# Hybrid attention and recurrent encoder layer with experts: recurrent blocks interleaved with the q, k, v projections, attention with E as the stationary operand

### Which function is being tuned?

```python
xn = rmsnorm(x, g_mix); proj = xn @ w_in            # x (16, 2048, 1024), w_in (1024, 7168)
q, k, v, x_lru, y_lru, gate_a, gate_r = split(proj)  # each (16, 2048, 1024)
# attention: 8 heads, per head 2 maps of 64 dimensions, v of 128 dimensions
q, k = rmsnorm(q, g_q), rmsnorm(k, g_k)              # over the 64 dimensions
p = softmax(q @ k.T / 8 + rel_bias[bucket(key - query)])   # bias is constant from a distance of 91 positions on
o = rmsnorm((p[map 0] - lam * p[map 1]) @ v, g_subln) * 0.8
# recurrent block, 8 channel blocks of 128
xc = depthwise_conv4(x_lru) + conv_b
for each direction: r, i = sigmoid(xc @ W_r + b_r), sigmoid(xc @ W_i + b_i)
    a = exp(-8 * r * softplus(-lambda)); h = scan(a, sqrt(1 - a * a) * i * xc)
lru = (h_fwd + h_bwd) * gelu(y_lru)
h = x + (sigmoid(gate_a) * (o @ w_pa) + sigmoid(gate_r) * (lru @ w_pl)) @ w_out
# experts: router softmax, each of 16 experts takes its top 256 tokens of a sequence, SwiGLU, residual
```

### What was edited?

The stages `norm`, `lru` and `att` of a sequence now follow each other without a fence, ordered by single semaphores. `norm` works on four tiles at a time with 8 input buffers. In the recurrent stage the engines work on different blocks at once (convolution of block c + 1 during block c, buffers doubled), and the q, k, v projections of all heads are done there, written to DRAM and read again per head. The two sigmoids of a direction are computed as tanh, the GeLU with one activation function, and a squared on GpSimd. In attention E is the stationary operand and V, with a 129th column of ones, the moving one, so that the sum over keys is a column of the result; the matmuls of a map's scores read 64 partitions; the bias matmuls cover only the columns in which the bias is not constant. In `post` the weights of the first blocks are loaded during attention, and projection, transposes and router work on three different tiles at once.

```diff
--- before.py
+++ after.py
+    q_scr = nc.dram_tensor("q_scr", [NSEQ, NH, 128, S], BF16).ap()
+    k_scr = nc.dram_tensor("k_scr", [NSEQ, NH, 128, S], BF16).ap()
+    v_scr = nc.dram_tensor("v_scr", [NSEQ, 128, 16, D], BF16).ap()
+    lru_scr = nc.dram_tensor("lru_scr", [NSEQ, 8, 128, S], BF16).ap()
...
+        def pool_lru_first(s):
+            load_w(d_wx, wx, 3072, 256, (s, 0))
+            load_w(d_wy, wy, 4096, 256, (s, 0))
+            load_w(d_wq, wq, 0, 256, (s, 0))
+            load_w(d_wk, wk, 1024, 256, (s, 0))
+            load_w(d_wv, wv, 2048, 512, (s, 0))
...
+        xb = [at(R1 + 32768 + 4096 * i, f"xb{i}", [128, D], F32) for i in range(8)]
...
+        NE_RING = 5
+        Eb = [at(R3 + 32832 + 2048 * i, f"E{i}", [128, 1024], BF16) for i in range(NE_RING)]
...
+        def pool_hsum(s, c):
+            G.wait_ge(DVc, ("scan", s, c, 1))
+            G.e.tensor_tensor(out=mm[0][:], in0=mm[0][:], in1=mm[1][:], op=ALU.add).then_inc(POc.sem, POc.up(("hsum", s, c)))
...
+                for dr in range(2):
+                    G.wait_ge(ACc, ("a", s, c, dr))
+                    if c > 0:
+                        if dr == 0:
+                            G.wait_ge(DVc, ("lru", s, c - 1))
+                        else:
+                            G.wait_ge(POc, ("hsum", s, c - 1))
+                    G.e.tensor_tensor(out=mm[dr][:], in0=ra[dr][:], in1=ra[dr][:], op=ALU.mult).then_inc(
+                        POc.sem, POc.up(("a2", s, c, dr)))
...
+        def pe_lru(s):
...
+            for c in range(8):
+                gate(c, 0)
+                gate(c, 1)
+                if c < 7:
+                    x_proj(s, c + 1, 0)
+                gate(c, 2)
+                if c < 7:
+                    x_proj(s, c + 1, 1)
+                gate(c, 3)
+                y_proj(c, 0)
+                gate(c, 4)
+                y_proj(c, 1)
+                for j in (5, 6, 7):
+                    gate(c, j)
+                for p in range(4):
+                    qk_proj(c, p)
+                    v_proj(c, p)
+                    blk(c, p)
+
...
+            def tanh(c, j):
+                dr, gt, half = j // 4, j // 2 % 2, j % 2
+                A.wait_ge(PEc, ("g", s, c, j))
+                if c > 0:
+                    A.wait_ge(DVc, ("scan", s, c - 1, dr))
+                A.e.activation(out=(ra, ib)[gt][dr][:, half * 1024:(half + 1) * 1024], in_=spair[j % 2][:], func=AF.Tanh,
+                               scale=0.5, bias=hb[:, gt, dr, c:c + 1]).then_inc(ACc.sem, ACc.up(("t", s, c, j)))
+
+            def gelu(c, h):
+                A.wait_ge(PEc, ("y", s, c, h))
+                if c > 0:
+                    A.wait_ge(DVc, ("lru", s, c - 1))
+                A.e.activation(out=gel[:, h * 1024:(h + 1) * 1024], in_=spair[2][:], func=AF.Gelu_apprx_tanh).then_inc(
+                    ACc.sem, ACc.up(("gelu", s, c, h)))
+
+            def decay(c, dr):
+                A.wait_ge(ACc, ("t", s, c, dr * 4 + 1))
+                A.e.activation(out=ra[dr][:], in_=ra[dr][:], func=AF.Exp, scale=nl2[:, dr, c:c + 1],
+                               bias=nl2[:, dr, c:c + 1]).then_inc(ACc.sem, ACc.up(("a", s, c, dr)))
+
+            def mult(c, dr):
+                A.wait_ge(POc, ("a2", s, c, dr))
+                A.e.activation(out=mm[dr][:], in_=mm[dr][:], func=AF.Ln, scale=-1.0, bias=one_c[:, 0:1]).then_inc(
+                    ACc.sem, ACc.up(("l", s, c, dr)))
+                A.wait_ge(ACc, ("l", s, c, dr))
+                A.e.activation(out=mm[dr][:], in_=mm[dr][:], func=AF.Exp, scale=0.5).then_inc(
+                    ACc.sem, ACc.up(("mult", s, c, dr)))
+
...
+            for c in range(8):
+                for j in range(4):
+                    tanh(c, j)
+                gelu(c, 0)
+                tanh(c, 4)
+                gelu(c, 1)
+                for j in (5, 6, 7):
+                    tanh(c, j)
+                decay(c, 0)
+                square(c, 0)
+                decay(c, 1)
+                rstd(c, 0)
+                mult(c, 0)
+                square(c, 1)
+                rstd(c, 1)
+                mult(c, 1)
+                square(c, 2)
+                rstd(c, 2)
+                square(c, 3)
+                rstd(c, 3)
...
+        def dve_lru(s):
+            def ix(c, dr):
+                V.wait_ge(ACc, ("t", s, c, dr * 4 + 3))
+                V.wait_ge(DVc, ("conv", s, c, 3))
+                V.e.scalar_tensor_tensor(out=ib[dr][:], in0=ib[dr][:], scalar=1.0, in1=xc[c % 2][:], op0=ALU.add,
+                                         op1=ALU.mult).then_inc(DVc.sem, DVc.up(("ix", s, c, dr)))
...
+            def b(c, dr):
+                V.wait_ge(DVc, ("ix", s, c, dr))
+                V.wait_ge(ACc, ("mult", s, c, dr))
+                V.e.scalar_tensor_tensor(out=ib[dr][:], in0=ib[dr][:], scalar=0.5, in1=mm[dr][:], op0=ALU.mult,
+                                         op1=ALU.mult).then_inc(DVc.sem, DVc.up(("b", s, c, dr)))
+
+            def scan(c, dr):
+                V.wait_ge(DVc, ("b", s, c, dr))
+                o = slice(None, None, -1 if dr else 1)
+                V.e.tensor_tensor_scan(out=mm[dr][:, o], data0=ra[dr][:, o], data1=ib[dr][:, o], initial=0.0,
+                                       op0=ALU.mult, op1=ALU.add).then_inc(DVc.sem, DVc.up(("scan", s, c, dr)))
+
+            dve_xev(s, 0, 0)
+            dve_xev(s, 0, 1)
+            dve_conv(s, 0)
             for c in range(8):
+                if c < 7:
+                    dve_xev(s, c + 1, 0)
+                if c > 0:
+                    dve_lru_out(s, c - 1)
+                ix(c, 0)
+                if c < 7:
+                    dve_xev(s, c + 1, 1)
+                    dve_conv(s, c + 1)
+                else:
+                    dve_strip(s, 0)
+                ix(c, 1)
+                vcp(c, 0)
+                qk(c, 0)
+                b(c, 0)
+                vcp(c, 1)
+                scan(c, 0)
+                qk(c, 1)
+                vcp(c, 2)
+                b(c, 1)
+                qk(c, 2)
+                vcp(c, 3)
+                qk(c, 3)
+                scan(c, 1)
+            dve_lru_out(s, 7)
...
+                Y.e.dma_start(out=q_scr[s, c], in_=qst[c % 2][:]).then_inc(d_qs[c % 2].sem, d_qs[c % 2].up((s, c), 16))
...
+        def key_tiles(qc):
+
+            near = [kc for kc in range(16) if -128 <= kc * 128 - qc * 512 <= 512]
+            wide = [kc for kc in near if 0 <= kc * 128 - qc * 512 <= 384]
+            far = [kc for kc in range(16) if kc not in near]
+            return far[:1] + wide + [kc for kc in near if kc not in wide] + far[1:]
+
+        units = [(h, qc, kc) for h in range(NH) for qc in range(4) for kc in key_tiles(qc)]
...
         def pe_att(s):
+            def scores(g):
+                h, qc, kc = units[g]
+                if g % 64 == 0:
+                    P.wait_ge(d_hd[h % 2], (s, h))
+                    P.wait_ge(DVc, ("strip", s, h))
                 if g >= 2:
                     P.wait_ge(ACc, ("exp", s, g - 2))
+                else:
+                    P.wait_ge(DVc, ("qk", s, 7, 2 + g))
+                near = near_cols(qc, kc)
                 for m in range(2):
+                    ps = slice(m * 64, (m + 1) * 64)
+                    ins = P.e.matmul(banks[g % 2 * 2 + m], kT[h % 2][ps, kc * 128:(kc + 1) * 128],
+                                     qT[h % 2][ps, qc * 512:(qc + 1) * 512], start=True, stop=True)
+                if near is not None:
+                    side, lo, hi, so_ = near
+                    for m in range(2):
+                        for j in range(2):
+                            ins = P.e.matmul(banks[g % 2 * 2 + m][:, lo:hi], ident_bf[:],
+                                             strips[h % 2][side * 2 + j][:, so_:so_ + hi - lo], start=False, stop=True,
+                                             skip_group_check=True)
                 ins.then_inc(PEc.sem, PEc.up(("s", s, g)))
 
+            def pv(g):
+                h, qc, kc = units[g]
                 P.wait_ge(ACc, ("exp", s, g))
+                first, last = g % 16 == 0, g % 16 == 15
+                if g == 0:
+                    P.wait_ge(POc, ("vone", s))
+                    P.wait_ge(DVc, ("vcp", s, 7, 3))
+                    P.wait_ge(ACc, ("rsl", s, 7, 3))
+                elif first:
+                    P.wait_ge(DVc, ("osb", s, g // 16 - 1))
+                for qs in range(4):
+                    for m in range(2):
+                        i = qs * 2 + m
+                        col = i % 3 * 132
+                        ins = P.e.matmul(banks[4 + i // 3][:, col:col + 129],
+                                         Eb[g % NE_RING][:, m * 512 + qs * 128:m * 512 + (qs + 1) * 128],
+                                         Vh[h % 2][:, kc, 0:129], start=(first and i % 3 == 0), stop=last, skip_group_check=True)
                 ins.then_inc(PEc.sem, PEc.up(("pv", s, g)))
 
...
+            scores(0)
+            scores(1)
```

(200 more changed lines are left out.)

1016 lines of the change are left out of this document (431 added, 585 removed).

### Where does the old version spend its time?

How to read it: one execution, slowest core, us unless ns; L and a number is a source line. 1 busy time by engine, 2 the same in 40 slices (tenths; PEclk the granted TensorE clock), 3 DMA queues, 4 the chain that set the end, 5 groups by cost and what they waited for, 6 DMA issues and landing times.

```text
span 6239.5 us, 63023 instructions; the slowest of 8 cores (6192.7 to 6239.5 us)
## 1 busy us (share of the span) xinstructions
PE 4227.6 (68%) x19795; PEld 1855.6 (30%) x20180; DVE 2888.0 (46%) x2875; ACT 2643.4 (42%) x3405; POOL 2183.9 (35%) x1672
## 2 busy tenths in 40 slices
PE   2342777777767834434777777777604999999989
PEld 1110233333323311111333333233202444444444
DVE  2554566766752224553777767712295111111111
ACT  3664566666741225663777767612100111111111
POOL 0112466666652201122666666631100222122121
PEclk9665899999978966666999999888757999999999
DMA  3101000001036531001000000084342999999998
GB/s 76 10 7 21 4 10 10 10 11 13 1 38 90 70 105 23 8 7 22 10 10 10 10 10 6 3 91 86 83 76 52 166 167 170 171 168 170 171 168 137
DMA packets 361063, 384.95 MB, mean 62 GB/s; under 512 B 229280, under 2 KB 229408, under 8 KB 360736
## 3 DMA queue, kind: packets, MB, share of 16 engines
q0 software_dynamic: 338416, 311.49, 35.2%
q1 hardware_dynamic: 22320, 69.40, 3.3%
HBM read 583.26 MB, written 58.72 MB: 103 GB/s over the span
## 4 chain that ended last, share of the span: by engine, by line
PE 49%; DVE 16%; ACT 16%; issue 8%; POOL 6%; DMA 3%; another core or an unknown queue 1%; ACTq 0%; DVEq 0%; SPq 0%; POOLq 0%
PE pb L297 16%; PE psp L297 14%; PE pb L1131 7%; ACT E_u L695 5%; POOL zacc_u L524 4%; PE pb L605 2%; DMA wv_u<-w_in 2%; DVE xc_u L414 2%; DVE zacc_u L763 2%; PE psp L593 2%; PE psp L594 2%; PE psp L595 1%; ACT E_u L698 1%; PE psp L590 1%
## 5 line engine op out<-in xcount | busy, mean ns | idle before, releaser
L524 POOL TENSOR_TENSOR zacc_u<-zacc_u,E_u 128x512 f32<-128x512 f32 x960 | 1394.2, 1452 | 672.6 <-ACT E_u L698 320.6
L763 DVE TENSOR_TENSOR zacc_u<-zacc_u,E_u 128x512 f32<-128x512 f32 x960 | 1063.1, 1107 | 536.4 <-ACT E_u L698 306.5
L695 ACT ACTIVATE E_u<-psp,far_t_u 128x1024 bf16<-128x1024 f32 x672 | 717.4, 1108 | 5.3 <-DVE zacc_u L763 3.7
L605 PE MATMUL pb<-E_u,Vh_u 128*128 128x512 bf16 x1978 | 605.2, 388 | 53.1 <-ACT E_u L695 41.3
L590 PE MATMUL psp<-qTh_u,kTz_u 128*128 128x512 bf16 x1280 | 388.5, 387 | 303.5 <-ACT E_u L695 258.4
L297 PE MATMUL psp<-xgT_u,gu_u 128*128 128x512 bf16 x2001 | 483.2, 391 | 79.6 <-DMA gu_u<-w_up_e 75.8
L297 PE MATMUL pb<-xgT_u,gu_u 128*128 128x512 bf16 x2014 | 467.9, 383 | 1.8
L1131 PE MATMUL pb<-dn_u,hgT_u 128*128 128x512 bf16 x2000 | 444.5, 379 | 8.1 <-DVE hgT_u L1200 5.3
L698 ACT ACTIVATE E_u<-psp 128x1024 bf16<-128x1024 f32 x352 | 356.5, 1019 | 96.7 <-PE psp L595 58.7
L358 PE MATMUL psp<-xcb_u,gw_u 128*128 128x512 bf16 x128 | 58.3, 533 | 461.0 <-ACT xcb_u L375 450.9
L1027 POOL DMA_DIRECT2D gu_u<-w_gate_e x64 | 50.2, 791 | 764.7 <-PE psp L1096 342.4
(11 more groups left out here) (191 smaller groups left out, 6556.4 us busy)
## 6 DMA issues: line engine op xcount, KB each, us to landing
gu_u<-w_gate_e POOLq DMA_DIRECT2D x64, 1024.0 KB, 43.3
gu_u<-w_up_e POOLq DMA_DIRECT2D x64, 1024.0 KB, 56.0
dn_u<-w_down_e POOLq DMA_DIRECT2D x64, 1024.0 KB
xb_u<-x SPq DMA_DIRECT2D x32, 512.0 KB, 3.7
xres_u<-x SPq DMA_DIRECT2D x32, 512.0 KB, 3.8
wpc_u<-w_in POOLq DMA_DIRECT2D x64, 256.0 KB, 5.5
out<-hbuf_u SPq DMA_DIRECT2D x32, 512.0 KB, 2.6
strip_f_u<-bias_strip SPq DMA_DIRECT2D x16, 576.0 KB, 6.2
```

The source lines that it names most:

```text
L524: G.e.tensor_tensor(out=zacc[0][:], in0=zacc[0][:], in1=Eb[g % 4][:, 0:512], op=ALU.add).then_inc(POc.sem, POc.up(("z", s, g)))
L605: ins = P.e.matmul(bO[m], Vh[h % 2][:, kc, :], Eb[g % 4][:, m * 512:(m + 1) * 512], start=(kc == 0), stop=(kc == 15))
L695: A.e.activation(out=Eb[g % 4][:], in_=spair[kc % 2][:], func=AF.Exp, bias=far_t[:, col:col + 1]).then_inc(ACc.sem, ACc.up(("exp", s, g)))
L763: V.e.tensor_tensor(out=zacc[1][:], in0=zacc[1][:], in1=Eb[g % 4][:, 512:1024], op=ALU.add).then_inc(DVc.sem, DVc.up(("z", s, g)))
```

### How long did it take before?

| | |
|---|---|
| median of 3 runs | 6244.56 us (6234.72 to 6415.1) |
| profiled execution, its own time | 6241.15 us |
| its span on the slowest core | 6239.5 us |
| TensorE matmuls busy | 4227.6 us (68%) |
| VectorE busy | 2888.0 us (46%) |
| ScalarE busy | 2643.4 us (42%) |
| GpSimd busy | 2183.9 us (35%) |

### What happened to the run time?

New time over old: 0.7315, so faster.

| | before | after |
|---|---|---|
| median of 10 runs | 6349.93 us (lowest 6228.73) | 4570.71 us (lowest 4559.48) |
| profiled execution, its own time | 6241.15 us | 4569.29 us |
| span of its slowest core | 6239.5 us | 4567.7 us |
| ratio of the times | | 0.7315, 95% interval 0.7293 to 0.7337 |

What follows compares the result with a forecast made beforehand. It took ScalarE and TensorE to bound attention, full engines with in-order waits the recurrent stage; 2 x (60+440+600+310) + 15 + 260 + 1480 gave 4575 us, plus 45 for stalls: 4620 us, range 4440 to 4860.

Steps and rivals of the forecast that it cites:

- 45 us were added for stalls: Whole kernel: 45 us on top of the summed 4575 us, for stalls that no profile row shows.
- Attention, 600 us a sequence: Attention stage: row sums leave both engines, ScalarE sets the far units and TensorE the near ones, 600 us.
- the 545 us of exponentials: ScalarE in attention: exponentials of 512 units, half at 1108 and half at 1019 ns, 545 us.
- Score matmuls, 0.43 us for two, and the eight narrow ones behind them at 61 ns each: TensorE in attention: per unit, two score matmuls take 0.43 us and eight narrow matmuls 61 ns each.
- Recurrent stage, 54 us a block, 440 us: Recurrent stage with projections: three full engines (41, 36, 40 us) and in-order waits make 54 us a block, 440 us.
- Start, 60 us, and 15 once: Norm stage: deeper buffers, with 6 MB of weights beside x, give about 60 us; constants add 15 us once.
- After attention, 310 us: After attention: the 25 us weight wait goes and two serial stretches of 118 us become about 55 each, 310 us.
- The 260 and 1480 us of the token choice and experts: Choice of tokens and experts: unchanged by the edit, 260 us and 1480 us.
- The way to slower, every block and unit serial, 7000 us: Waits make each recurrent block serial (940 us) and each attention unit too (1100 us): about 7000 us, slower at chance 0.01.
- leave both engines: Attention: the row sums, shared by two engines before, are no longer work of either; part of the 600 us term.

### Why was the prediction right, and where its terms were not?

**The outcome.** The kernel went from 6241 to 4569 us (profiled executions); the ratio over all executions that are compared is 0.7315. The main cause is attention, 1229 to 562 us in the first sequence and 1218 to 560 in the second. Before, ScalarE (805 us busy), TensorE (892), VectorE (820) and GpSimd (754) each had 61 to 73% of the stage as work, in one order with waits between them. The chain of work that ended last runs through all of them there, and no entry of it has more than 14%. The change takes work from all four at once, and leaves 522 us on ScalarE and 542 on TensorE, nearly without gaps. No single part explains it. In the kernel before, the additions of the row sums left out alone save 85 us a sequence; the projections of six of the eight heads left out alone, 153; both together, 287, more than the sum. That leaves attention at 939 us. What is still in it and not in the kernel after: the other projections, ScalarE's 159 us of finishing steps, and bias matmuls of full width, which cost 94 us a sequence when put back into the kernel after together with scores over all 128 partitions. How these three share the 377 us was not measured one by one, nor were E as the stationary operand, the fifth E buffer and the new order of the units tried alone. The 305 us saved at the start and after attention are read from the traces alone, without a run.

**The forecast of 4620 us, range 4440 to 4860.** The measured 4570.71 is inside. The sum of the terms was 4575, and 45 us were added for stalls that the terms turned out not to need. That the sum is within 8 us is luck in part: attention came 78 us under its terms, and the recurrent stage 29, the start 30 and the part after attention 15 over theirs.

- *Attention, 600 us a sequence.* It took 562 and 560. The mechanism stood: ScalarE sets the units of distant keys, TensorE the near ones, which have the bias. With full-width bias matmuls put back, 94 us a sequence came on, though ScalarE's work was nearly the same (527 us against 522). TensorE is not far behind in the distant units either: one needs 0.87 us of it, against 1.00 us on ScalarE. The step that failed is the 545 us of exponentials, taken from mean lengths of 1108 and 1019 ns. Lengths overlap: eight of the longer instructions in a row took 8.13 us in the kernel after, 1.00 us from start to start, and ScalarE was busy for 522 us, finishing steps with it. The kernel before shows it too: 34 of the 1108 ns instructions were busy for 36.5 us in all. The Trainium skill, "ScalarE: Activation LUTs", section "What ACT_TABLE_LOAD costs", says that back-to-back activations overlap by about 93 ns. The trace agrees in the main and gives a little more, 0.11 to 0.12 us: the mean lengths are 1108 ns before and 1121 ns after, and the starts stand 998 ns apart.
- *Score matmuls, 0.43 us for two, and the eight narrow ones behind them at 61 ns each.* In their places stood 0.32 us and 0.55 us (69 ns each). The two half-row matmuls start together, but TensorE gives the time back where it goes between half and full rows: scores over all 128 partitions took 0.43 us and the eight matmuls in front of the next pair 0.45. Both sums are 0.87 to 0.88 us; the forecast, 0.43 + 0.49, was 0.92. The Trainium skill, "TensorEngine Tiling (Array Packing)", section "Key Properties", says that a change of tiling mode drains TensorE. By that rule, the trace agrees: 0.10 us more in front of the pair, and about 0.1 behind it, as the pair takes 0.32 us where one matmul of 512 columns takes 0.215 in a row of its kind.
- *Recurrent stage, 54 us a block, 440 us.* It took 57.2 us a block in the mean, and 456 and 453 us. The forecast took the largest engine load (41 us on VectorE) and 13 us of waits. TensorE was busy for 45.7 of 57.4 us and VectorE for 39.3, so no engine is full. The stage is a chain that goes back and forth between TensorE and ScalarE: the projections on TensorE have 40% of the chain that ended last, most of the rest is gates, tanh, decay, logarithm and the norms of q and k. VectorE's scans, which the forecast counted in the load that sets the block, are hardly in it, two of sixteen. With the projection and convolution of the next block moved behind the last scan, a block took 76.5 us and the kernel 4829. So working on two blocks at once is worth 260 us. Before, a block took 57.3 us without the projections; now it takes as long with them.
- *Start, 60 us, and 15 once.* It was 94 and 71 us to the first gate. The forecast left out the filling of the pipeline: at the start of either sequence ScalarE waits 20.2 us for the first gates, behind the first block's projection and convolution, which have nothing to hide them. This is the worst term by share, 165 us where 135 were forecast.
- *After attention, 310 us.* It took 317 and 318. The 26 us wait for weights is gone, and the two serial stretches went from 102 and 103 us to 42 and 41, some 61 us less each, where the forecast took 63 less from 118. The 260 and 1480 us of the token choice and experts, 1740 in sum, came to 1736.
- *The way to slower, every block and unit serial, 7000 us.* It did not come about. It put a serial block at 117 us, 500 a sequence more than the forecast; with projection and convolution one block behind the other a block took 76.5 us, 130 a sequence more.

**Row sums.** The reading that they "leave both engines" was right, but their price depends on the kernel. Left out of the kernel before, they bring 170 us. Put back into the kernel after, in their old form, they cost 853 us: VectorE has the finishing steps now, is busy for 910 of 993 us, and each of its additions lasts 1123 ns beside GpSimd's. The 129th column costs TensorE one column in 129.

### What carries over to other kernels?

Where four engines are each two thirds busy and pass work to each other in one order, one part taken away can show little: leave out two, alone and together, before you name a bound. The same part can cost far more in a tight kernel than it saved in a loose one (853 us against 170 here). Take the pace of an instruction from the starts of a run of them on the timeline, not from its mean length. Before a narrower matmul is counted as a gain, look at the instructions on both sides of it.

### What did the runs show of the hardware?

- **VectorE beside GpSimd.** The same addition of 512 columns took 0.69 us with GpSimd idle and 1.12 us in the mean with GpSimd adding; four fused products of 128 columns went from 1.13 to 2.93 us in one place, and the mean of one from 344 to 721 ns. The Trainium skill, "SBUF — State Buffer", section "Who interferes with whom", says that a VectorE instruction with two SBUF inputs contends with a GpSimd instruction that reads SBUF; the trace agrees. The finishing steps touch neither E nor the sums and slowed all the same, by more than the additions. Scalings of 128 columns with a single tensor as input were among them, 282 to 713 ns in the mean.
- **Half-row matmuls.** Two of 64 rows on the two halves of the partitions started together and needed 0.32 us in place of 0.43, and the full-row matmuls in front of the next pair 0.10 us more, so between full-row work the pair gained nothing.
- **Stationary reloads.** Eight matmuls of 129 columns, each with a stationary operand of its own, took 0.45 us in a full-row stretch, 56 ns each. A matmul of 512 columns took 0.215 us there, so 129 columns alone would be 54 ns by its pace, an estimate. Reloading for each of them did not show in the pace.
- **The clock.** In the recurrent stage the granted clock was 0.68 before, with TensorE busy for 179 of 477 us, and 0.91 after, with 358 of 456 us. With the blocks one behind the other it was 0.82, with 378 of 588 us.
